# The first group's routing and 184 of its expert rows moved within a decoder layer

### Which function is being tuned?

```python
def peer(h, p):                      # h: tokens x 2048; 8 heads, 128 keys, top 16
    q = (h @ p['peer_wq']).reshape(tb, PEER_HEADS, 2, PEER_DKEY // 2)
    s = jnp.einsum('nhpk,hpek->nhpe', q, p['peer_subkeys'])
    v, ix = lax.top_k(s, PEER_TOPK)
    cand = (v[:, :, 0, :, None] + v[:, :, 1, None, :]).reshape(tb, PEER_HEADS, -1)
    cid = (ix[:, :, 0, :, None] * PEER_KEYS + ix[:, :, 1, None, :]).reshape(tb, PEER_HEADS, -1)
    sc, sel = lax.top_k(cand, PEER_TOPK)
    eid = jnp.take_along_axis(cid, sel, axis=-1)
    g = jax.nn.softmax(sc, axis=-1)
    act = jax.nn.gelu(jnp.einsum('nd,nhkd->nhk', hb, p['peer_u'][eid]), approximate=False)
    return jnp.einsum('nhk,nhkd->nd', g * act, p['peer_v'][eid])

x = x + merged @ p['w_out']
x = x + peer(rms_norm(x, p['norm_ffn']), p)
```

### What was edited?

The first group's routing leaves its own stage. The stage behind the first front now only computes the key scores, and ScalarE copies them to SBUF; the routing runs in eight pieces in the background of the second front's first projection, before and between the first u rows. The paces of the second front are cut, so that 328 of the first group's 512 rows are worked there. The GELU stage moves from behind the compression stages to behind the memory attention. The last 184 v rows are worked in the tail, 46 behind each of the four pieces of the second group's first routing, still through five slots. The second group's rows use a ring of eleven slots: those five and six more.

```diff
+MORE = 6
...
-            if next(self.stream, "dotted") != "dotted":
-                self.done += 1
+            self.done += next(self.stream, None) == "row"
...
-                        G.bg(pace[kq])
+                        G.bg(pace[i][kq] if isinstance(pace, list) else pace[kq])
...
-                G.bg(pace)
+                    G.bg(pace * (u % 2))
...
+    def __init__(self, ring, number, tile, k):
+        self.tile, self.k = tile, k
+        slot, turn = number % len(ring.rows), number // len(ring.rows)
+        self.row = ring.rows[slot]
+        self.landed, self.used = (ring.landed[slot], 16 * (turn + 1)), (ring.used[slot], turn + 1)
+        self.free = (ring.used[slot], turn) if turn else ring.before[slot] if slot < len(ring.before) else None
...
+def gather_row(nc, pool, table, ids, pick):
+    if pick.free:
+        pool.wait_ge(*pick.free)
+    nc.gpsimd.indirect_dma_start(pick.row, None, table, bass.IndirectOffsetOnAxis(ids, 0)).then_inc(pick.landed[0], 16)
...
+def stage_first_scores(nc, tag, n, qT, scores, u, v, x1_dram, y_prompt):
...
-                act.wait_ge(shifted, t + 1)
-                nc.scalar.activation(n.gate[:, t, :], n.gate[:, t, :], ACT.Exp).then_inc(exped, 1)
-
-        @block.vector
-        def _(dve):
-            dve.wait_ge(iota_loaded, 16)
-            for t in range(2):
-                dve.wait_ge(scored, t + 1)
-                for piece in range(4):
-                    router.route(dve, piece, t, P, ps[:, t, :, :], n.gate[:, t, :], n.eid[:, t, :])
+                act.wait_ge(scored, t + 1)
+                nc.scalar.copy(scores[:, t, :, :], ps[:, t, :, :])
...
+    def route(t, piece):
+        n.first_router.route(dve, piece, t, P, n.first_scores[:, t, :, :], n.gate[:, t, :], n.eid[:, t, :])
+        return "routed"
+
+    dve.wait_ge(n.iota_loaded, 16)
+    for piece in range(4):
+        yield route(0, piece)
     for t in (0, 1):
-        for pick in n.u_picks[t]:
-            dot_row(nc, n, dve, pick, n.hx[:, t, :], n.dots[:, t, pick.k:pick.k + 1])
-            yield
+        for pick in u_picks[0][t]:
+            if t == 0 and pick.k in (5, 10, 15, 20):
+                yield route(1, pick.k // 5 - 1)
+            dot_row(nc, dve, pick, n.hx[:, t, :], n.dots[:, t, pick.k:pick.k + 1])
+            yield "row"
     dve.drain().then_inc(n.first_dotted, 1)
     while not n.gelu_begun:
         yield "dotted"
...
+def first_group_exp(nc, n, act, t):
+
+    act.wait_ge(n.first_shifted, t + 1)
+    nc.scalar.activation(n.gate[:, t, :], n.gate[:, t, :], ACT.Exp).then_inc(n.first_exped, 1)
...
-            G.bg(2 * PICKS - G.done)
+            while G.done < 2 * PICKS:
+                G.bg(1)
...
+        s0 = sb("s0", [P, 2 * PH, PK])
+        more = sb("more", [P, MORE, D])
+        ring = Ring([n.ring[:, s, :] for s in range(RING)] + [more[:, s, :] for s in range(MORE)], n.last_landed, n.last_used,
+                    before=[(n.used[s], -(-(4 * PICKS - s) // RING)) for s in range(RING)])
+        (u_picks, u_rows), (v_picks, v_rows) = plan_picks(ring, tiles, True)
...
-            stage_norm(nc, tag("na"), G, tiles, n, n.g["norm_attn"], hT, pace=pace["norm"])
+            stage_norm(nc, tag("na"), G, tiles, n, n.g["norm_attn"], hT)
...
-                pace=pace["project"], ahead=lambda sp: sp.dma_start(decays[:, :], n.c["ret"]).then_inc(n.ret_loaded, 16))
+                pace=pace["first"], ahead=lambda sp: sp.dma_start(decays[:, :], n.c["ret"]).then_inc(n.ret_loaded, 16),
+                aside=(lambda act, i: first_group_exp(nc, n, act, i // 4) if i in (1, 4) else None) if second else None)
+            if routing:
+                routing.close()
+            oT = branch.enter_context(sb("oR", [P, 8, C]))
...
-            if second:
-                stage_first_gelu(nc, n, G)
...
+                stage_first_gelu(nc, n, G)
...
+        n.first_picks = plan_picks(Ring([n.ring[:, s, :] for s in range(RING)], n.landed, n.used), (0, 1), False)
...
-        pace = dict(norm=6, project=(2, 2, 2, 1), merge=(5, 2), small=1, retention=2, states=4, attend=2, compress=1, cached=(16, 13, 8, 5),
-                    memory=(22, 20))
+        pace = dict(norm=4, first=[(4, 0, 0, 0), (1, 1, 2, 1)] + 4 * [(2, 2, 1, 1)], project=(1, 1, 1, 1), merge=(3, 1), small=1, retention=2, states=2, attend=1,
+                    compress=1, cached=(8, 6, 4, 2), memory=(10, 10))
...
+            routing = ExitStack()
...
+                n.first_scores = routing.enter_context(sbuf(nc, "scores", [P, 2, 2 * PH, PK]))
+                stage_first_scores(nc, "fe", n, qT, n.first_scores, u, v, n.x1_dram, y_prompt)
+            rb = lambda name, shape, dt=F32: routing.enter_context(sbuf(nc, "fr_" + name, shape, dt))
+            n.first_router = Router(nc, rb, n.iota, n.first_exped, n.first_shifted, n.routed)
+            qT, h2 = front(nc, n, B, es, None, pace, routing)
```

More of the change, by code:

```diff
@@ L415, in __init__, with stage_project @@
         self.kind, self.pairs, self.table, self.first_scale = kind, pairs, table, first_scale
-def stage_project(nc, tag, n, G, w, col0, nblk, src, home, cols=None, finish=None, pace=(0, 0, 0, 0), ahead=None):
+def stage_project(nc, tag, n, G, w, col0, nblk, src, home, cols=None, finish=None, pace=(0, 0, 0, 0), ahead=None,
+                  aside=None):
     C = cols or G.C
@@ L531, in _ @@
                     last.then_inc(rooted, 1)
+                if aside:
+                    aside(act, i)
         @block.vector
@@ L2004, in _, with __init__ @@
             nc.vector.tensor_copy(sk[:, :, :], ps[:, :, :])
+class Ring:
+    def __init__(self, rows, landed, used, before=()):
+        self.rows, self.landed, self.used, self.before = rows, landed, used, before
 class Pick:
[L2010 to L2017, removed]
-    number = itertools.count()
[L2021 to L2033, removed]
@@ L2036, in gather_row @@
[L2036 to L2046, removed]
@@ L2049, in add_row @@
-def add_row(nc, n, dve, pick, weight, x):
-    dve.wait_ge(n.landed[pick.slot], pick.landed)
-    nc.vector.scalar_tensor_tensor(x, n.ring[:, pick.slot, :], weight, x, ALU.mult, ALU.add).then_inc(n.used[pick.slot], 1)
+    def __init__(self, ring, number, tile, k):
[4 more added lines that the diff above has]
+        self.free = (ring.used[slot], turn) if turn else ring.before[slot] if slot < len(ring.before) else None
@@ new lines, in plan_picks @@
+def plan_picks(ring, tiles, samples):
+    number = itertools.count()
+    tables = []
+    for _table in range(2):
+        picks = {t: [Pick(ring, next(number), t, k) for k in range(PICKS)] for t in tiles}
+        tables.append((picks, [Pick(ring, next(number), None, b) for b in range(NS)] if samples else []))
+    return tables
+def gather_row(nc, pool, table, ids, pick):
+    if pick.free:
+        pool.wait_ge(*pick.free)
+    nc.gpsimd.indirect_dma_start(pick.row, None, table, bass.IndirectOffsetOnAxis(ids, 0)).then_inc(pick.landed[0], 16)
@@ L2052, in add_row, with dot_row @@
+def dot_row(nc, dve, pick, h, out):
+    dve.wait_ge(*pick.landed)
+    nc.vector.scalar_tensor_tensor(pick.row, pick.row, 1.0, h, ALU.mult, ALU.mult, accum_out=out).then_inc(pick.used[0], 1)
+def add_row(nc, dve, pick, weight, x):
+    dve.wait_ge(*pick.landed)
+    nc.vector.scalar_tensor_tensor(x, pick.row, weight, x, ALU.mult, ALU.add).then_inc(pick.used[0], 1)
     dve.drain()
@@ L2062, in __init__ @@
         self.nc, self.iota, self.exped, self.shifted, self.routed = nc, iota, exped, shifted, routed
-        self.s0, self.s1 = sb("s0", [P, G, PK]), sb("s1", [P, G, PK])
+        self.s1 = sb("s1", [P, G, PK])
         self.val, self.idx, self.idf = sb("val", [P, PH, 2, TOPK]), sb("idx", [P, PH, 2, TOPK], U32), sb("idf", [P, PH, 2, TOPK])
@@ L2079, in top16, with route @@
             dve.drain()
-    def route(self, dve, piece, number, rows, scores, g, out):
+    def route(self, dve, piece, number, rows, s0, g, out):
         nc, r = self.nc, slice(0, rows)
-        s0, s1, val, idx, idf, top, pos = self.s0, self.s1, self.val, self.idx, self.idf, self.top, self.pos
+        s1, val, idx, idf, top, pos = self.s1, self.val, self.idx, self.idf, self.top, self.pos
         part, parf, e01, ef, sm = self.part, self.parf, self.e01, self.ef, self.sm
@@ L2139, in key_scores @@
     return last
-def stage_first_experts(nc, tag, n, qT, u, v, x1_dram, y_prompt):
+def stage_first_scores(nc, tag, n, qT, scores, u, v, x1_dram, y_prompt):
+    u_picks, v_picks = n.first_picks
     with ExitStack() as es:
-        sb = lambda name, shape, dt=F32: es.enter_context(sbuf(nc, f"{tag}_{name}", shape, dt))
         sem = lambda name: new_sem(nc, es, f"{tag}_{name}")
         ps = es.enter_context(nc.psum_tensor(tag + "_ps", [P, 2, 2 * PH, PK], F32))
-        iota_loaded, scored, shifted, exped = sem("iota_loaded"), sem("scored"), sem("shifted"), sem("exped")
-        router = Router(nc, sb, n.iota, exped, shifted, n.routed)
+        scored = sem("scored")
```

(101 more changed lines are left out.)

5 lines of the change are left out of this document (removed).

### Where does the old version spend its time?

The page is one execution under the profiler, slowest core; times in us unless marked ns, Lnnn a source line. Parts: engine busy times, 40 slices in busy tenths (PEclk is TensorE's granted clock), DMA queues, the critical chain, the costliest instruction groups (busy, mean ns, idle before and its releaser), DMA issues. The chain is left out here.

```text
span 5759.9 us, 39215 instructions
## 1 busy us (share of the span) xinstructions
PE 3588.7 (62%) x14876; PEld 2848.0 (49%) x14876; DVE 2980.3 (52%) x3780; ACT 368.1 (6%) x906; POOL 1937.1 (34%) x1048
## 2 busy tenths in 40 slices
PE   7889969898429568944155886998500000555556
PEld 6778858787427457833145775877400000222222
DVE  1120231100485665744885567563599998545553
ACT  1010110100000000100020001000000000000000
POOL 0000000000033444312544454361077777555554
PEclk9999969999769669965575896699755555577778
DMA  4434413344259789866767798897199888899998
GB/s 145 148 113 152 132 59 128 125 151 174 74 228 394 275 308 398 333 236 225 298 230 283 303 392 345 346 384 277 60 369 371 346 357 350 330 350 361 357 359 321
DMA packets 404413, 1524.36 MB, mean 265 GB/s; under 512 B 41394, under 2 KB 102162, under 8 KB 267546
## 3 DMA queue, kind: packets, MB, share of 16 engines
q0 software_dynamic: 150336, 1094.78, 47.9%
q1 hardware_dynamic: 215618, 410.26, 20.6%
q10 hardware_dynamic: 38272, 16.82, 1.1%
HBM read 1502.70 MB, written 23.23 MB: 265 GB/s over the span
## 5 line engine op out<-in xcount | busy, mean ns | idle before, releaser
L2039 POOL DMA_INDIRECT ring<-in_peer_u,eid x256 | 463.3, 1810 | 2346.5 <-DVE gate L2129 1576.9
L2039 POOL DMA_INDIRECT ring<-in_peer_v,eid x256 | 508.5, 1986 | 621.8 <-DVE hx L2051 566.6
L1896 PE MATMUL m_psg<-hT,W 128*128 128x256 f32 (+1 forms) x3072 | 687.6, 386 | 22.9 <-DVEq L157 22.9
L2039 POOL DMA_INDIRECT ring<-in_peer_u,ex_eid x256 | 547.2, 2138 | 427.3 <-DVE ex_gate L2129 235.5
L2051 DVE SCALAR_TENSOR_TENSOR hx<-ring,dots,hx 128x2048 f32<-128x2048 f32 x256 | 601.5, 2350 | 94.2 <-DMA ring<-in_peer_v,eid 79.8
L1896 PEld LDWEIGHTS m_psg<-hT,W 128*128 128x128 f32 x3072 | 590.0, 192 | 117.4 <-DVEq L157 25.1
L2297 PE MATMUL ex_ps<-ring,ex_wdiag 128*128 128x512 f32 x768 | 417.3, 709 | 338.6 <-DMA ring<-in_peer_v,ex_eid 338.6
L2046 DVE SCALAR_TENSOR_TENSOR ring<-ring,hx 128x2048 f32<-128x2048 f32 x256 | 578.5, 2287 | 92.7 <-DMA ring<-in_peer_u,eid 71.1
L2046 DVE SCALAR_TENSOR_TENSOR ring<-ring,h 128x2048 f32<-128x2048 f32 x256 | 583.4, 2291 | 50.4 <-DMA ring<-in_peer_u,ex_eid 49.5
L2051 DVE SCALAR_TENSOR_TENSOR ex_x<-ring,ex_dots,ex_x 128x2048 f32<-128x2048 f32 x160 | 376.5, 2353 | 346.9 <-DMA ring<-in_peer_v,ex_eid 340.0
L2039 POOL DMA_INDIRECT ring<-in_peer_v,ex_eid x256 | 393.5, 1537 | 375.9 <-PE ex_ps L2297 281.3
(11 more groups left out here) (480 smaller groups left out, 4400.7 us busy)
## 6 DMA issues: line engine op xcount, KB each, us to landing
W<-in_w_in SPq DMA_DIRECT2D x200, 1024.0 KB, 5.3
W<-in_w_branch SPq DMA_DIRECT2D x48, 1024.0 KB, 7.9
W<-in_w_out SPq DMA_DIRECT2D x32, 1024.0 KB, 5.1
W<-in_w_mem_kv SPq DMA_DIRECT2D x16, 1024.0 KB, 5.1
W<-in_peer_wq SPq DMA_DIRECT2D x16, 1024.0 KB, 5.0
ms_keys<-in_cache_mem_k SPq DMA_DIRECT2D x8, 1024.0 KB, 11.9
mv_vals<-in_cache_mem_v SPq DMA_DIRECT2D x8, 1024.0 KB, 15.8
na_x<-in_x_prompt SPq DMA_DIRECT2D x4, 1024.0 KB, 7.1
```

What stands on the lines that cost most here:

```text
L1896: last = nc.tensor.matmul(out[:, b, 0:C], n.W.slot(unit)[:, k, b * P:(b + 1) * P], rows[:, k0 + k, 0:C], start=(first and k == 0), stop=(f ...
L2039: nc.gpsimd.indirect_dma_start(n.ring[:, pick.slot, :], None, table, bass.IndirectOffsetOnAxis(ids, 0)).then_inc(n.landed[pick.slot], 16)
```

### How long did it take before?

| | us |
|---|---|
| median of 3 runs (lowest, highest) | 5747.46 (5739.86, 5751.81) |
| the profiled execution's own time | 5761.73 |
| its span in the profile | 5759.9 |
| first front, with the memory rows | 0 to 1510 |
| routing of the first group | 1510 to 1640 |
| second front | 1640 to 4120 |
| tail | 4120 to 5760 |
| ScalarE's longest wait in the GELU stage, for VectorE's last u rows | 119.8 |

### What was predicted before the run?

TensorE bounds projections and merges, VectorE's row operations with the gathers the sample stages and tail. The tail begins 360 us earlier and takes net 365 more, a draw, a few us less for eased weight contention: 5740 us, range 5640 to 5840.

### Did it help?

Faster: a run takes 1.0% less time than it did.

The changed kernel takes 5688.86 us (median of 4 runs, 5678.60 to 5698.38), the kernel before, on the same chips, 5749.64 us (4 runs, 5739.86 to 5754.91). The ratio is 0.9896, with a 95% interval from 0.9872 to 0.9919: 61 us or 1.0% faster. The forecast was 5740 us, with 5640 to 5840 as its range.

The account below looks back on a forecast made before the run.

Parts of the forecast that it names:

- less contention for the weights: Second front: halved paces also ease contention for the weights, a few us less in the total.
- chances 0.46 and 0.39: Whole kernel: 0.46 for faster by over 0.2%, 0.39 for slower; within 0.2% had 0.15.
- The tail would begin 360 us earlier: Ahead of the tail: the savings of the front, in sum, let the tail begin 360 us earlier.
- the routing and the first norm: Ahead of the first projection: the routing stretch falls from 130 to about 12 us; 18 rows leave the norm, 27 saved.
- The price put on the projection for it, 15 us: First projection: the routing's 112 us of VectorE work go into it and lengthen it by some 15 us.
- The later GELU stage would save 100 us and cost 50 us: GELU stage moved behind the memory stage, about 19 rows left open: saves some 100 of 348 us, costs 50.
- From compression to the cached keys 185 us would be saved (100 and 85): Compression to cached keys: 100 us from moving the GELU stage, 85 of 412 us from halved paces.
- The rest of the list: Other front terms, among them halved paces: 40 us in retention, 60 of 237 us in a sample and attention stage.
- Residual, last norm and query projection would pay 60 us for 32 rows: End of the second front: these stages now carry 32 rows and take 60 us more.
- The first stretch of the tail would grow by 460 us for 184 rows: Tail's first 58 us: with 184 rows at 2.4 us about 500, with waits on five slots 520; 460 more.
- Eleven slots would give 25 us in the tail's u stretch (the dot products) and 70 us in its v stretch (the weighted adds): Tail with eleven slots: u stretch gains 25 us; v stretch, at DMA share 1.0 and with more rows landed, 70 less.
- The strongest other way: Tail: gathers stay within 360 GB/s, rows cost 2.9 us, slots give 20; tail 475 longer, 5860 us; slower had chance 0.39.

### Why was the prediction right?

The change makes the kernel 61 us (1.0%) faster because two of its three parts gain more than the third loses. Taken back one at a time from the changed kernel (5688.86 us), the eleven slots are worth 167 us (5855.59 us with five), the routing under the first projection is worth 106 us (5794.68 us with a stage of its own), and the moved rows with their paces and the later GELU stage cost 210 us (5479.19 us with all rows back in the second front). 167 + 106 - 210 is 63, against 61 measured. The third part alone, with five slots and the routing in its own stage, ran once, at 5958.32 us beside 5759.64 us for the kernel before.

The prediction had a tail that begins 360 us earlier and takes 365 us more, so +5 us in sum, and took 5740 us, some 12 us less than that, for less contention for the weights, which it read from no row. In the traces the tail begins 351 us earlier and takes 288 us more. The account of the parts was right in kind; that the time fell into a range 200 us wide says little, and the direction was nearly a toss (chances 0.46 and 0.39). Step by step:

- *The tail would begin 360 us earlier.* It does by 351 us. Of this the routing and the first norm were put at 145 us (118 and 27) ahead of the first projection; the trace shows 152 us. The price put on the projection for it, 15 us, did not come: it took 186 us instead of 197 us from first to last matmul. It works 24 rows now and 43 before, and TensorE's waits for weights in it, 13.1 us before, are gone. With the routing taken out again and the same rows its stretch was 189 us instead of 188 us. TensorE was busy for 179 of those 188 us and waited for VectorE's results only once in them for more than 2 us, for 6.7 us.
- *The later GELU stage would save 100 us and cost 50 us.* The sizes came of a wrong reading. ScalarE's wait of 119.8 us for VectorE's last u rows began while TensorE was still at the compression; TensorE stood still for 83.9 us, in which VectorE worked 33 rows and not 39. These are the waits of TensorE at the GELU stage, before and then after:

```profile
PE np_ps L998 <- ACTq L157: 83.9, 1, 83.9
```

```profile
PE m_psg L1899 <- ACTq L158: 9.7, 1, 9.7
```

  At its new place the stage has 3 rows left to force and not 19, as its pace lets VectorE work the 10 rows before them while TensorE is busy for 55 us with the last matmuls of the memory attention. So the move looks like 74 us gained against 50 forecast, but a wait that is filled with work that must be done is no gain by itself. With all rows in the second front, a later GELU stage took away a wait of 167.4 us of ScalarE (131.0 us of TensorE) and gave only 6.5 us (5472.68 instead of 5479.19 us).
- *From compression to the cached keys 185 us would be saved (100 and 85).* It was 135 us: 83 us of the wait, less 21 us as the compression works 48 rows now and 32 before, and 73 us in the attention with the cached keys, where 38 rows fewer are worked, 1.9 us each. The rest of the list made up for it: 7 us more from the routing and the first norm, the 15 us on the projection that were not paid, 51 us around retention against 40 us, and 24 us at the memory attention against 10 us.
- *Residual, last norm and query projection would pay 60 us for 32 rows.* They paid 57 us, 1.8 us a row. In residual and norm, where 22 of them are worked, VectorE is busy for 73 of the 80 us.
- *The first stretch of the tail would grow by 460 us for 184 rows.* It grew from 58 us to 515 us, by 457 us. VectorE is busy for 486 of 515 us there: 184 weighted adds of 2.35 us and the routing.
- *Eleven slots would give 25 us in the tail's u stretch (the dot products) and 70 us in its v stretch (the weighted adds).* This is the term that was mis-sized, and the main reason why the kernel is 51 us below the forecast. Before and after, the two stretches gave 51 us and 94 us, and the sample rows and the end some 25 us more; putting five slots back alone cost 167 us. The estimate for the v stretch took the DMA busy share of 0.94 for a measure of the rate, 0.94 x 736 = 692 us. But the share went from 0.94 to 1.00 while the rate went from 357 to 413 GB/s, by 16%. At a busy share of 0.94 the DMA engines still had rate to give, and more rows in flight took it. A landing took 8.3 us (median) with five slots and about 19 us with eleven. An estimate from these rows: the rate times the landing time is the data in flight, 358 GB/s x 8.3 us = 3.0 MB and 413 GB/s x 19 us = 7.8 MB, so fewer than three rows of 1.05 MB against more than seven.
- *The strongest other way: gathers don't exceed 360 GB/s whatever the slots, 5860 us.* It didn't come, and its 475 us do not follow from its own figures: 184 x 2.9 us is 534 us, less the old 58 us and the 20 us of the slots 456 us. The profile before already spoke against the ceiling, with slices at 394 and 398 GB/s in the second front, gathers and weights together. In the changed kernel's profile three slices (of 142 us each) stand at 421 or 422 in the v stretch:

```profile
GB/s 142 149 111 154 128 72 116 135 141 172 113 288 349 258 255 245 264 238 184 194 243 269 283 268 332 230 296 391 368 371 402 411 387 335 418 364 422 422 421 362
```

  The Trainium skill's page "HBM Reference" (Specifications (TRN2)) gives a core about 358 GB/s as its share when both cores of a pair stream, and about 425 GB/s when it streams alone. By that page the rival's ceiling holds for another case; the trace agrees, with 422 GB/s from a core that runs alone.
- *Less contention for the weights, a few us.* No run isolates it. In the kernel before TensorE waits 27 us for weights in the first projection and the three merges (13.1 and 13.9 us), in the changed kernel not at all; these 27 us are part of the 351 us.

What the prediction did not do is set the moved rows' two prices side by side. Its own terms had them: without the routing, the front's terms come to 257 us gained for the 184 rows, and the tail's stretch pays 460 us, a loss of 203 us. Measured it is 210 us. A row costs 1.3 us in the second front (244 us for 184 rows, with the GELU stage early) and 2.5 us in the tail (457 us), as in the front part of it hides under TensorE: in a merge, 17 more rows cost 8 us. That difference, 1.1 to 1.2 us for each of 184 rows, is the 210 us that the moved rows lose, and it was to be had from the kernel before, whose second merge took 182 us with 40 rows in it and 168 us in the first front with none. So the fastest kernel that ran, 5472.68 us, is the change with all but 18 of the moved rows back in the second front.

### What carries over to other kernels?

A background operation costs its own time only where its engine is the bound; before it is moved, price it in both places, and let it stay where another engine is busy throughout. A wait that is filled with work that must be done anyway is no gain to be had; ask where that work goes, and ask for how long of it the other engines stand still too. When a change bundles several parts, a small sum can hide a large loss: here the parts were +167, +106 and -210 us, and taking each out alone showed it.

### What did the runs show of the hardware?

- A busy share of the DMA engines near 1 says little about the rate: it was 0.94 at 357 GB/s with five slots and 1.00 at 413 GB/s with eleven, for the same gathers of 1 MB. A wait of the issuing engine for free slots (272 us of 740, with five slots) beside waits of the consumers for landings (335 us) was the better sign.
- A row of the background, a gather of 1 MB and a VectorE operation of 2.3 us, cost 0.5 us beside a merge that TensorE bounds (17 rows, 8 us, of which 4.4 us were waits for weights) and 2.5 us where VectorE had nothing beside it (52 rows in 131 us, 184 rows in 457 us).
- VectorE could be taken from 66 to 168 us of work in a projection of 188 us without TensorE losing time (189 against 188 us), at a granted clock of 0.97 in both, close to the level of 2.4 GHz.
